# Odd layer: queries and keys projected with the weights stationary instead of the tokens, and the norm's factor of the queries moved into the exponential

## The chip, the cores and the metric

The kernel runs on one core of a Trainium2 chip. The metric is the device time of one launch in microseconds (us). The instruction streams of the core's engines run side by side and meet at semaphores: TensorE (PE in the profile) multiplies, VectorE (DVE) and ScalarE (ACT) do elementwise work, GpSimd (POOL) does little here besides issuing some transfers, and SyncE (SP) issues the large ones.

## The reference

A network over 256 tokens of width 1024, all in float32: layer 0 (even), layer 1 (odd), then a further block with mixture branches, cross attention and a large retrieval layer. Each layer is a gated feed-forward block, a mixer, a second feed-forward block and a gated embedding. The change touches only the mixer of layer 1:

```python
def odd_mixer(h, w_in, b_f, w_out):            # h is rms_norm(x) * gain
    q, k, v, f_logit = split(h @ w_in, ...)     # 16 heads of 64 each, and 16 forget logits
    logc = cumsum(log_sigmoid(f_logit + b_f), axis=1)
    out = fox_attention(q, k, v, logc)          # causal softmax(q k^T / 8 + logc_q - logc_k) v
    return out @ w_out
```

`rms_norm` multiplies each token (row) by its own factor, the reciprocal root of its mean square. That factor commutes with the projection, so the kernel multiplies with raw tokens (times the gain) and applies the factor to the results.

## The kernel before, in words

**Products.** Every weight matrix streams from HBM through `raw`, a ring of three buffers, in units of four blocks of 128 rows by 512 columns (1 MB). ScalarE rounds a unit to `w_hi` (`split_hi`, line 276), VectorE makes the rest `w_lo` (`split_lo`, line 281, or one of its four blocks at a time, `split_lo_part`, line 288). Both must be done two units ahead (`LEAD`); the buffers of unit u are those of unit u+3. Activations lie turned (features on partitions) as `x_hi` and `x_lo`. One product is three matmuls, hi by hi, hi by lo, lo by hi (`product`, lines 321, 322 and 325), with 128 tokens as the stationary operand and 512 weight columns moving, so a unit is 24 matmuls of 512 columns, and its result has tokens on partitions, one bank for each of the two tiles of 128 tokens.

**The odd mixer.** `tensor_odd`, `scalar_odd` and `vector_odd` are the three instruction streams of this stage, written out by hand; `pool_odd` is GpSimd's part. `unit(i)`, i from 0 to 11, projects: n = i // 2 is 0 and 3 for queries of heads 0 to 7 and 8 to 15, 1 and 4 for keys, 2 and 5 for values, two units each, in the banks `PAIRS_C[n]`. The first six units come first, with the forget gate between them (line 1447: logits for all tokens; line 1457: turned back; lines 1565 to 1575: log sigmoid; line 1464: running sums over tokens by a triangular matrix of ones). `out_c` takes a block out of its bank times the norm's factor (`rstd(t)`), ScalarE the first token tile and VectorE the second, into `q_in` and `k_in`, which have 66 columns a head: the two extra ones carry the running sums and ones, so that the scores come with the forget bias. `tensor_turn_c` then turns heads 0 to 7 with 32 transposes (line 328) and `turned_out` copies them to `qt_c` and `kt_c` (lines 891 and 893).

**Attention.** The loop over s in `tensor_odd` has `N_CHAIN` = 21 steps. `Attention` "C0" (heads 0 to 7) runs its steps at s = 0 to 7, "C1" at s = 8 to 15; a step is two heads of one token tile (tile 0, with 128 keys, in the first four, tile 1, with 256, in the last four). At step s TensorE makes scores of step s (line 981), turns the weights of s-2 (line 328) and at odd s multiplies the values of s-5 and s-4 (line 1016). VectorE adds the causal mask (1061), takes the negated maximum (1070), inverts the sums of s-1 (1085), scales its weights (1095) and makes the low part of outputs (1103); ScalarE takes the exponential (1046) with the maximum as its bias. Units 6 to 11 lie in steps 0 to 5, the 32 transposes of heads 8 to 15 in steps 6 to 9 (eight a step), and the first products with `od_out`, the output projection, in steps 10 to 17 (`tensor_begin`) and 16 to 18 (`tensor_begun_rest`).

## Time and profile before

| what | value |
| --- | --- |
| time, median of 3 runs | 2036.18 us (2035.55 to 2036.57) |
| time of the profiled execution | 2035.51 us |
| its span in the profile | 2033.7 us |
| span of the odd mixer's attention loop (steps 0 to 20) | 715.49 to 785.05 us |
| TensorE busy | 2021.6 us (99%) |
| VectorE, ScalarE busy | 1545.1 us (76%), 1076.7 us (53%) |
| TensorE's granted clock | full in all 40 slices |

The profile lists busy time by engine, the chain of work that ended last, groups of instructions, and gives for any stretch its instructions with start and duration. A matmul's duration there holds its way through the array, so matmuls overlap in the records; the pace is the distance from one start to the next. The profiled execution takes 1.81 us more than its span, for what lies around the span.

### The profile page before, as it was taken

What the parts mean: (1) busy time and instruction counts of PE and PEld (TensorE: products, weight loads), DVE (VectorE), ACT (ScalarE), POOL (GpSimd) and SP (SyncE); (2) the same over time, 40 slices, a digit from 0 to 9 for tenths busy, and PEclk for the clock granted to TensorE, in tenths of its full rate; (3) what the DMA queues carried; (4) which work ended last, traced back from release to release, by engine and by line L of the source; (5) the groups of instructions that cost most, each with busy time, mean ns of one, the idle gap of its engine ahead of it and who ended that gap; (6) DMA issues with size and microseconds to landing.
All of it is one profiled execution on the core that took longest, in us unless ns stands there. A gap on an engine that the chain in (4) does not pass through costs nothing.

```text
span 2033.7 us, 26358 instructions
## 1 busy us (share of the span) xinstructions
PE 2021.6 (99%) x10387; PEld 1699.7 (84%) x10387; DVE 1545.1 (76%) x2469; ACT 1076.7 (53%) x1332; POOL 23.3 (1%) x38
## 2 busy tenths in 40 slices
PE   9999999999999999999999999999999999999998
PEld 7888888888888887888888888888888888888887
DVE  7886778876977566887675756999989857677675
ACT  6445764446444556444557556556566654444443
POOL 0000000000000000000000000000000000000000
PEclk9999999999999999999999999999999999999999
DMA  7654345554555442555454535466799998777773
GB/s 264 227 195 169 128 177 192 202 186 169 205 194 199 153 158 110 206 187 194 184 207 150 182 127 205 161 234 228 238 292 288 302 331 318 306 302 280 283 285 114
DMA packets 97033, 433.76 MB, mean 213 GB/s; under 512 B 7728, under 2 KB 41152, under 8 KB 52496
## 3 DMA queue, kind: packets, MB, share of 16 engines
q1 hardware_dynamic: 95584, 426.51, 58.5%
q0 software_dynamic: 1328, 5.58, 0.8%
q8 instruction: 83, 1.36, 0.3%
q14 instruction: 38, 0.31, 0.0%
HBM read 397.46 MB, written 34.60 MB: 212 GB/s over the span
## 4 chain that ended last, share of the span: by engine, by line
PE 97%; DVE 2%; ACT 1%; issue 0%; DMA 0%; POOLq 0%; POOL 0%; DVEq 0%; ACTq 0%
PE banks L321 23%; PE banks L325 23%; PE banks L322 23%; PE banks L2195 13%; PE banks L2198 7%; PE banks L328 3%; PE banks L2418 1%; PE banks L981 1%; PE banks L1016 1%; DVE w_lo L281 1%; DVE arena L662 0%; PE banks L507 0%; PE banks L2258 0%; PE banks L406 0%; ACT arena L1046 0%
## 5 line engine op out<-in xcount | busy, mean ns | idle before, releaser
L281 DVE TENSOR_TENSOR w_lo<-raw,w_hi 128x2048 fp32r<-128x2048 f32 x333 | 761.8, 2290 | 269.8 <-ACT w_hi L276 268.2
L276 ACT ACTIVATE w_hi<-raw 128x2048 fp32r<-128x2048 f32 x335 | 640.4, 1914 | 471.6 <-PE banks L325 451.1
L321 PE MATMUL banks<-w_hi,x_both 128*128 128x512 f32 (+2 forms) x1488 | 581.3, 391 | 0.8 <-ACT x_both L1032 0.4
L325 PE MATMUL banks<-w_hi,x_both 128*128 128x512 f32 (+2 forms) x1488 | 577.2, 388 | 0.0
L322 PE MATMUL banks<-w_lo,x_both 128*128 128x512 f32 (+2 forms) x1488 | 576.9, 388 | 0.0
L321 PEld LDWEIGHTS banks<-w_hi,x_both 128*128 128x128 f32 x1488 | 279.4, 188 | 58.8 <-issue 1.1
L325 PEld LDWEIGHTS banks<-w_hi,x_both 128*128 128x128 f32 x1488 | 279.4, 188 | 56.6
L322 PEld LDWEIGHTS banks<-w_lo,x_both 128*128 128x128 f32 x1488 | 279.5, 188 | 54.9
L321 PE MATMUL banks<-w_hi,a_both 128*128 128x512 f32 x608 | 239.8, 394 | 0.3 <-DVE a_both L1103 0.2
L325 PE MATMUL banks<-w_hi,a_both 128*128 128x512 f32 x608 | 236.9, 390 | 0.0
L322 PE MATMUL banks<-w_lo,a_both 128*128 128x512 f32 x608 | 236.8, 389 | 0.0
L2195 PE MATMUL banks<-x_both,w_hi 128*128 128x512 f32 x640 | 203.8, 400 | 0.0
L662 DVE STREAM_TRANSPOSE arena<-mid 32x128 f32<-32x128 f32 x640 | 193.6, 302 | 9.1
L2195 PE MATMUL banks<-a_both,w_hi 128*128 128x512 f32 x512 | 160.8, 395 | 0.0
L2198 PEld LDWEIGHTS banks<-x_both,w_lo 128*128 128x128 f32 x640 | 120.3, 188 | 28.3
L321 PEld LDWEIGHTS banks<-w_hi,a_both 128*128 128x128 f32 x608 | 114.2, 188 | 25.1 <-issue 1.7
L325 PEld LDWEIGHTS banks<-w_hi,a_both 128*128 128x128 f32 x608 | 114.1, 188 | 23.9
L322 PEld LDWEIGHTS banks<-w_lo,a_both 128*128 128x128 f32 x608 | 114.3, 188 | 22.6
L2198 PE MATMUL banks<-x_both,w_lo 128*128 128x256 f32 x640 | 126.0, 278 | 0.0
L2198 PEld LDWEIGHTS banks<-a_both,w_lo 128*128 128x128 f32 x512 | 96.2, 188 | 22.7
L2198 PE MATMUL banks<-a_both,w_lo 128*128 128x256 f32 x512 | 100.6, 278 | 0.0
L2195 PEld LDWEIGHTS banks<-x_both,w_hi 128*128 128x128 f32 x640 | 97.4, 189 | 0.1
(238 smaller groups left out, 1674.1 us busy)
## 6 DMA issues: line engine op xcount, KB each, us to landing
raw<-in_w SPq DMA_DIRECT2D x337, 1024.0 KB, 4.8
parked_t<-arena SPq DMA_DIRECT2D x32, 512.0 KB, 9.5
arena<-parked_t SPq DMA_DIRECT2D x8, 2048.0 KB, 10.1
arena<-parked_a SPq DMA_DIRECT2D x32, 512.0 KB, 5.8
parked_a<-one_i SPq DMA_DIRECT2D x21, 512.0 KB, 7.6
parked_a<-mid SPq DMA_DIRECT2D x11, 512.0 KB, 7.6
raw<-in_w SPq DMA_DIRECT2D x12, 256.0 KB, 7.1
one_i<-in_alibi POOLq DMA_DIRECT2D x1, 1024.0 KB, 6.3
```

Source lines behind the costliest of these rows:

```text
L276: act.activation(w_hi[:, u % RING, :, :], raw[:, u % RING, :, :], ACT.Copy).then_inc(*act_done.mark("w_hi", u))
L281: e.tensor_tensor(w_lo[:, u % RING, :, :], raw[:, u % RING, :, :], f32(w_hi[:, u % RING, :, :]), ALU.subtract).then_inc(*dve_done.mark("w_ ...
L321: pe.matmul(out, hi, w_hi[:, s, b, 0:width], start=start, stop=False)
L322: pe.matmul(out, hi, w_lo[:, s, b, 0:width], start=False, stop=False)
L325: return pe.matmul(out, lo, w_hi[:, s, b, 0:width], start=False, stop=stop)
L328: return pe.transpose(out, src, ident[0:src.shape[0], 0:src.shape[0]])
L662: last = dve.transpose(dst[:, :, :, q, :], src[:, :, :, o, :])
L981: last = pe.matmul(bank[b][:, j * nk:(j + 1) * nk], self.q(h0 + j, n), self.k(h0 + j)[:, k0:k0 + nk], start=True, stop=not self.masks)
L1016: last = pe.matmul(out, self.v(rh + j, tiles[i]), self.ext_at(r)[:, (j * len(tiles) + i) * P:(j * len(tiles) + i + 1) * P], start=i == 0, ...
L2195: pe.matmul(out[:, :], w_hi[:, s, b, at:at + P], source(k).rearrange("p s t -> p (s t)"), start=k == 0, stop=False)
L2198: last = pe.matmul(out[:, 0:T], w_lo[:, s, b, at:at + P], source(k)[:, 0, :], start=False, stop=k == KC - 1)
L2418: last = pe.matmul(bank[banks[j // 4]][:, j % 4 * P:(j % 4 + 1) * P], hot_i[:, slot, j // 2, :, j % 2], hot_j[:, slot, 1 + k, j // 2, :, j ...
```

## The change

Queries and keys (n = 0, 1, 3, 4) are projected with the weights as the stationary operand and 256 tokens moving (`tensor_turned_unit`): four groups of 128 weight columns, three matmuls each, 48 matmuls of 256 columns a unit. The result comes with head features on partitions, two heads in each half bank, so nothing is turned. Keys need the norm's factor along the free axis: two transposes make `rstd_row`, VectorE multiplies it in (`keys_c_out`). Queries are only copied times 1/8 by ScalarE (`queries_c_out`); their factor is the exponential's `scale`, the maximum is multiplied by it as well, and the query side of the running sums is divided by it. The sums are made as rows of 16 heads, and three transfers that GpSimd issues (`pool_sums`) put them into partitions 64 and 65 of `qt_c` and `kt_c`. Units 6 to 9 now hold keys and then queries of heads 8 to 15 (`stored`), units 10 and 11 are spread over steps 4 to 7 by token tile, and the splits for `od_out` are spread over steps 5 to 14.

```diff
...
+o0 = first["od_in"]
+stored[o0 + 6:o0 + 10] = [o0 + 8, o0 + 9, o0 + 6, o0 + 7]
...
+def tensor_turned_unit(pe, u, ks, pair, ready=None, between=None, name=None):
+    s = u % RING
+    for k in ks:
+        b = k - ks[0]
+        if between and 2 * b == len(ks):
+            between()
+        lo_made = ready(k) if ready else None
+        for i, (weights, tokens) in enumerate(((w_hi, x_hi), (w_lo, x_hi), (w_hi, x_lo))):
+            if i == 2 and lo_made:
+                pe.wait_ge(*lo_made)
+            for g in range(4):
+                last = pe.matmul(bank[pair[g // 2]][:, g % 2 * T:(g % 2 + 1) * T], weights[:, s, b, g * P:(g + 1) * P],
+                                 tokens[:, k, :], start=k == 0 and i == 0 and g % 2 == 0, stop=k == KC - 1 and i == 2,
+                                 skip_group_check=True)
+                if i == 2 and b == len(ks) - 1 and g % 2:
+                    last.then_inc(*pe_done.mark("unit", u, g // 2))
+                    if name:
+                        pe_done.also("block", *name, g // 2)
...
             last = act.activation(self.ex_at(s)[:, j * nk:(j + 1) * nk], self.soft(s)[:, j, :], ACT.Exp,
-                                  bias=self.col(1, s)[:, j:j + 1], accum_out=self.col(2, s)[:, j:j + 1])
+                                  bias=self.col(1, s)[:, j:j + 1], accum_out=self.col(2, s)[:, j:j + 1],
+                                  scale=self.scale(self.steps[s][0]) if self.scale else 1.0)
...
             dve.tensor_reduce(self.col(1, s), self.soft(s), AX, ALU.max, negate=True).then_inc(
-                *dve_done.mark("low" if sink is None else "max", key, s))
+                *dve_done.mark("low" if sink is None and not self.scale else "max", key, s))
+            if self.scale:
+                dve.wait_ge(*dve_done["max", key, s])
+                dve.tensor_scalar(self.col(1, s), self.col(1, s), self.scale(n), None,
+                                  ALU.mult).then_inc(*dve_done.mark("low", key, s))
...
-q_in, k_in = view(0, NT, HEADS_C, WC), view(2112, NT, HEADS_C, WC)
+rstd_row, sum_rows = view(0, T), view(256, 3, T)[0:HEADS_C, :, :]
...
-                     diagonal=True, base=8 * half, more=view(6272, 2, BLK))
+                     diagonal=True, base=8 * half, more=view(6272, 2, BLK), scale=lambda n: rstd(n))
...
-    i = 2 * (j % 4)
-    src, name, scale, dst = ((q_in, f"qc{half}", SC, qt_c), (k_in, f"kc{half}", 1.0, kt_c))[j // 4]
-    return (lambda t, x: src[:, t, 8 * half + x, :]), name, i, j % 4, scale, dst[:, 8 * half:8 * half + 8, :]
...
 def tensor_odd(pe, prev, hand):
     o0 = first["od_in"]
...
-            pe.wait_ge(*act_done["c", n - 2])
-            pe.wait_ge(*dve_done["c", n - 2])
-        tensor_unit(pe, u, x_at(), KC, range(k0, k0 + 4), PAIRS_C[n], BLK,
-                    ready=(lambda k: begin_lift(pe, "mix1", k)) if n == 0 else None,
-                    between=(lambda: tensor_normed(pe, "mix1", prev, 1, MIX1_BANKS)) if i == 0 else None,
-                    name=("c", n) if k0 else None)
+        name = ("c", n) if k0 else None
+        if tiles[0] == 0:
+            take(pe, u)
+            if n >= 2 and not k0:
+                if n - 2 in KEYS_C + VALUES_C:
+                    pe.wait_ge(*dve_done["c", n - 2])
+                if n - 2 in QUERIES_C + VALUES_C:
+                    pe.wait_ge(*act_done["c", n - 2])
+        if n in VALUES_C:
+            tensor_unit(pe, u, x_at(), KC, range(k0, k0 + 4), PAIRS_C[n], BLK, name=name, tiles=tiles)
+        else:
+            tensor_turned_unit(pe, u, range(k0, k0 + 4), PAIRS_C[n],
+                               ready=(lambda k: begin_lift(pe, "mix1", k)) if n == 0 else None,
+                               between=(lambda: tensor_normed(pe, "mix1", prev, 1, MIX1_BANKS)) if i == 0 else None,
+                               name=name)
     unit(0)
...
     last.then_inc(*pe_done.mark("forget", 0))
+    pe.wait_ge(*pool_done["rstd", "mix1"])
+    for t in range(NT):
+        last = transpose_to(pe, bank[2][:, t * P:(t + 1) * P], rstd(t).broadcast_to([P, P]))
...
-            last = pe.matmul(bank[0][:, n * 16:(n + 1) * 16], upto[:, s, n * P:(n + 1) * P], lf[:, s, :],
-                             start=s == 0, stop=s == n)
+    for s in range(NT):
+        last = pe.matmul(bank[0][0:HEADS_C, s * P:T], lf[:, s, :], upto[:, s, s * P:T], start=s == 0, stop=s == NT - 1,
+                         skip_group_check=True)
     last.then_inc(*pe_done.mark("forget", 2))
     unit(5)
-    tensor_turn_c(pe)
+    pe.wait_ge(*act_done["c", 0])
...
+    pe.wait_ge(*act_done["rstd_row"])
+    pe.wait_ge(sums_moved, 48)
     for s in range(N_CHAIN):
-        if s < 4:
-            pe.wait_ge(*(act_done, dve_done)[s % 2]["turned", "kc0", 2 * s])
         if s == 5:
             pe.wait_ge(*act_done["c", 4])
-            pe.wait_ge(*dve_done["c", 4])
-        if 8 <= s < 12:
-            pe.wait_ge(*act_done["turned", "qc1", 2 * (s - 8)])
-            pe.wait_ge(*dve_done["turned", "kc1", 2 * (s - 8)])
         if s in (N_CHAIN - 5, N_CHAIN - 4, N_CHAIN - 3):
             tensor_begun_rest(pe, "mix1", first["od_out"] + 1, "C1", 0, s - N_CHAIN + 5)
         att_c[1].tensor_step(pe, s - 8)
         att_c[0].tensor_step(pe, s)
-        if s < 6:
+        if s < 4:
             unit(6 + s)
-        if 6 <= s < 10:
-            if s == 6:
+        elif s < 8:
+            unit(8 + s // 2, (s % 2,))
+        if BEGIN + 1 <= s < BEGIN + 9:
+            if s == BEGIN + 1:
                 pe.wait_ge(*act_done["c", 5])
                 pe.wait_ge(*dve_done["c", 5])
-            for j in (s - 6, s - 2):
-                src, name, i, _, _, _ = turn_c(1, j)
-                free = [((act_done, dve_done)[j // 4], ("turned", name, i - 2))] if s > 6 else ()
-                tensor_turn(pe, name, src, WC, i, 2, 6 + j // 4, free)
-        if BEGIN + 1 <= s < BEGIN + 9:
-            if s == BEGIN + 1:
-                pe.wait_ge(*act_done["turned", "qc1", 6])
-                pe.wait_ge(*dve_done["turned", "kc1", 6])
-            tensor_begin(pe, first["od_out"], "C0", s - BEGIN - 1)
+            tensor_begin(pe, first["od_out"], "C0", s - BEGIN - 1, by_parts=True)
     tensor_begun_rest(pe, "mix1", first["od_out"] + 1, "C1", 0, UB - 1)
...
+def turned_c(dst, n, b):
...
+    for r in range(2):
+        yield dst[0:DC, h0 + r:h0 + 4:2, :], psum[64 * r:64 * r + 64, :, :], rstd_row[64 * r:64 * r + 64, :]
+def queries_c_out(act, n, bs=(0, 1)):
+    for b in bs:
+        act.wait_ge(*pe_done["block", "c", n, b])
+        for place, psum, _ in turned_c(qt_c, n, b):
+            last = act.activation(place, psum, ACT.Copy, scale=SC)
+    last.then_inc(*act_done.mark("c", n))
+def keys_c_out(dve, n, bs=(0, 1)):
+    for b in bs:
+        dve.wait_ge(*pe_done["block", "c", n, b])
+        for place, psum, row in turned_c(kt_c, n, b):
+            last = dve.tensor_tensor(place, psum, row.unsqueeze(1).broadcast_to([DC, 2, T]), ALU.mult)
+    last.then_inc(*dve_done.mark("c", n))
 def scalar_odd(act, prev, hand):
...
+    act.wait_ge(*pe_done["rstd_row"])
+    act.activation(rstd_row, bank[2][:, 0:T], ACT.Copy).then_inc(*act_done.mark("rstd_row"))
+    queries_c_out(act, 0)
     split_hi(act, o0 + 3 + LEAD)
     act.wait_ge(*dve_done["forget", "below"])
...
-        _, name, i, b, scale, dst = turn_c(0, j)
-        turned_out(act, 0, name, i, whole(dst, i, 2, WC), b, scale)
+    values_c_out(act, 0, 2)
     for s in range(N_CHAIN):
         att_c[0].scalar_step(act, s)
         att_c[1].scalar_step(act, s - 8)
-        if s < 6:
-            split_hi(act, o0 + 6 + s + LEAD)
-            if s % 2:
-                out_c(act, 0, 3 + s // 2)
-        if 6 <= s < 10:
-            _, name, i, _, scale, dst = turn_c(1, s - 6)
-            turned_out(act, 0, name, i, whole(dst, i, 2, WC), 6, scale)
+        if s == 4:
+            queries_c_out(act, 4)
+        if s in SPLIT_C:
+            split_hi(act, o0 + SPLIT_C[s] + LEAD)
+        if s == 8:
+            values_c_out(act, 0, 5)
         if s == N_CHAIN - 3:
             split_hi(act, first["od_out"] + LEAD)
     scalar_to_h(act, first["od_out"], KC, hand, ahead=1)
...
     split_lo(dve, o0 + 2 + LEAD)
-    out_c(dve, 1, 0)
+    dve.wait_ge(*act_done["rstd_row"])
...
-    out_c(dve, 1, 1)
+    keys_c_out(dve, 1)
     dve.wait_ge(*pe_done["forget", 2])
-    sums = shaped(bank[0][:, 0:NT * HEADS_C], NT, HEADS_C, 1)
-    dve.tensor_scalar(q_in[:, :, :, DC + 1:], sums, 1.0 / SC, None, ALU.mult).then_inc(*dve_done.mark("forget", "q"))
-    dve.tensor_scalar(k_in[:, :, :, DC:DC + 1], sums, -1.0, None, ALU.mult).then_inc(*dve_done.mark("forget", "k"))
+    sums = bank[0][0:HEADS_C, 0:T]
+    dve.wait_ge(*dve_done["forget", "inverse"])
+    dve.tensor_tensor(sum_rows[:, 0, :], sums, sum_rows[:, 2, :], ALU.mult).then_inc(*dve_done.mark("forget", "sums"))
+    dve.tensor_scalar(sum_rows[:, 1, :], sums, -1.0, None, ALU.mult).then_inc(*dve_done.mark("forget", "sums"))
...
-        _, name, i, b, scale, dst = turn_c(0, j)
-        turned_out(dve, 1, name, i, whole(dst, i, 2, WC), b, scale)
+    values_c_out(dve, 1, 2)
     for s in range(N_CHAIN):
         att_c[1].vector_step(dve, s - 8)
         att_c[0].vector_step(dve, s)
-        if s < 6:
-            split_lo(dve, o0 + 6 + s + LEAD)
-            if s % 2:
-                out_c(dve, 1, 3 + s // 2)
+        if s in (2, 3):
+            keys_c_out(dve, 3, (s - 2,))
+        if s < 4:
+            split_lo(dve, o0 + SPLIT_C[s] + LEAD)
         if 6 <= s < 10:
-            _, name, i, _, scale, dst = turn_c(1, s - 2)
-            turned_out(dve, 1, name, i, whole(dst, i, 2, WC), 7, scale)
+            split_lo_part(dve, first["od_out"], s - 6)
+        if 11 <= s < 15:
+            split_lo_part(dve, first["od_out"] + 1, s - 11)
+        if s == 8:
+            values_c_out(dve, 1, 5)
         if s == N_CHAIN - 2:
             split_lo(dve, first["od_out"] + LEAD)
...
-    pool.memset(q_in[:, :, :, DC:DC + 1], 1.0 / SC)
-    pool.memset(k_in[:, :, :, DC + 1:], 1.0).then_inc(*pool_done.mark("cleared", "odd"))
+def pool_sums(pool):
+    pool.wait_ge(*dve_done["a_lo", "ffa1", NFC - 1])
+    pool.wait_ge(*pool_done["rstd", "mix1"])
+    pool.memset(view(8320, 2 * HEADS_C * T)[DC:WC, :], 1.0).then_inc(*pool_done.mark("ones", "odd"))
+    pool.wait_ge(*pool_done["ones", "odd"])
+    pool.wait_ge(*dve_done["forget", "sums"])
+    pool.dma_start(qt_c[DC:DC + 1, :, :], sum_rows[:, 2, :]).then_inc(sums_moved, 16)
+    pool.dma_start(qt_c[DC + 1:WC, :, :], sum_rows[:, 0, :]).then_inc(sums_moved, 16)
+    pool.dma_start(kt_c[DC:DC + 1, :, :], sum_rows[:, 1, :]).then_inc(sums_moved, 16)
```

## Rows read from the trace of the kernel before

**Rows 1.** The page's head and its first part: busy us, share, instructions.
```profile
span 2033.7 us, 26358 instructions
PE 2021.6 (99%) x10387; PEld 1699.7 (84%) x10387; DVE 1545.1 (76%) x2469; ACT 1076.7 (53%) x1332; POOL 23.3 (1%) x38
```

**Rows 2.** The page's fourth part, the chain that ended last, by engine.
```profile
PE 97%; DVE 2%; ACT 1%; issue 0%; DMA 0%; POOLq 0%; POOL 0%; DVEq 0%; ACTq 0%
```

**Rows 3.** Windows of the loop: us, busy by engine, granted clock, DMA share, GB/s.
```profile
739.64:753.57 13.93, 13.93 (x69) 11.32 (x68) 9.12 (x14) 7.32 (x15) 0.00 (x0) 1.00 0.44 152
753.57:758.71 5.14, 5.14 (x41) 4.33 (x40) 4.72 (x14) 2.80 (x8) 0.00 (x0) 1.00 0.56 204
758.71:764.04 5.33, 5.13 (x50) 4.33 (x49) 4.94 (x16) 4.78 (x19) 0.00 (x0) 1.00 0.00 0
764.04:778.36 14.32, 13.90 (x93) 10.56 (x92) 11.35 (x37) 9.47 (x37) 0.00 (x0) 1.00 0.01 2
```

**Rows 4.** Timeline of TensorE in the odd mixer: start, us, instructions.
```profile
705.88 0.74 PE L1464 MATMUL banks<-one_i,consts_sb 128*128 128x16 f32 x6
712.00 3.65 PE L328 MATMUL banks<-consts_sb,arena 128*66 128x128 f32 x32
...
783.24 0.40 PE L321 MATMUL banks<-w_hi,x_both 128*128 128x512 f32 x1
```

**Rows 5.** Timeline of TensorE at the kernel's end, 512 and 256 columns.
```profile
2019.67 0.39 PE L2569 MATMUL banks<-w_lo,x_both 128*128 128x512 f32 x1
...
2024.66 0.39 PE L2570 MATMUL banks<-w_hi,x_both 128*128 128x512 f32 x1
2024.89 0.28 PE L2568 MATMUL banks<-w_hi,x_both 128*128 128x256 f32 x1
...
2027.64 0.28 PE L2570 MATMUL banks<-w_hi,x_both 128*128 128x256 f32 x1
```

**Rows 6.** Timeline of VectorE: unit 5's split, then step 8 of the loop.
```profile
703.24 2.29 DVE L281 TENSOR_TENSOR w_lo<-raw,w_hi 128x2048 fp32r<-128x2048 f32 x1
...
759.81 0.42 DVE L1061 TENSOR_TENSOR banks<-banks,consts_sb 128x256 f32<-128x256 f32 x1
760.26 0.42 DVE L1070 TENSOR_REDUCE stat<-banks 128x2 f32<-128x256 f32 x1
760.61 0.15 DVE L1085 RECIPROCAL stat<-stat 128x2 f32<-128x2 f32 x1
760.80 0.62 DVE L1095 TENSOR_SCALAR one_i<-one_i,stat 128x256 f32<-128x256 f32 x2
761.33 0.48 DVE L1103 TENSOR_TENSOR a_both<-banks,a_both 128x128 fp32r<-128x128 f32 x2
761.72 0.68 DVE L893 TENSOR_SCALAR arena<-banks 66x512 f32<-66x512 f32 x1
```

**Rows 7.** Groups of VectorE, 683 to 800 us: maximum, sum out of a bank.
```profile
L1070 DVE TENSOR_REDUCE stat<-banks 128x2 f32<-128x512 f32 x8 | 5.5, 692 | 0.3
...
L588 DVE TENSOR_TENSOR h<-banks,h 128x512 f32<-128x512 f32 x3 | 2.0, 685 | 0.7 <-PE banks L325 0.7
```

**Rows 8.** Groups of VectorE, 240 to 300 us (even layer): one block's split.
```profile
L288 DVE TENSOR_TENSOR w_lo<-raw,w_hi 128x512 fp32r<-128x512 f32 x8 | 5.5, 684 | 0.0
```

**Rows 9.** Timeline of ScalarE, step 4 of the loop.
```profile
741.90 0.47 ACT L1046 ACTIVATE one_i<-banks,stat 128x256 f32<-128x256 f32 x1 [0.60 <-DVE stat L1070]
...
742.82 1.91 ACT L276 ACTIVATE w_hi<-raw 128x2048 fp32r<-128x2048 f32 x1
```

**Rows 10.** Groups of ScalarE, 683 to 800 us: a head pair out of a bank.
```profile
L891 ACT ACTIVATE arena<-banks 66x512 f32<-66x512 f32 x8 | 4.7, 592 | 3.3 <-PE banks L328 3.3
```

**Rows 11.** Timeline of GpSimd: it issues a small transfer.
```profile
502.48 0.58 POOL L1615 DMA_DIRECT2D one_i<-in_w_f  x1
```

**Rows 12.** The DMA view: GpSimd's small transfers, KB, us from issue to landing.
```profile
small<-in_sinks POOLq DMA_DIRECT2D x1, 4.0 KB, 6.6
one_i<-in_b_f POOLq DMA_DIRECT2D x1, 8.0 KB, 3.2
```

More of the change, by code:

```diff
@@ L510, in tensor_plain_unit, with tensor_unit @@
             pe_done.also("used", u)
-        def tensor_unit(pe, u, operand, chunks, ks, pair, width, base=0, ready=None, between=None, name=None):
+        def tensor_unit(pe, u, operand, chunks, ks, pair, width, base=0, ready=None, between=None, name=None, tiles=(0, 1)):
             hi, lo = operand
             s = u % RING
-            for t in range(NT):
+            for t in tiles:
                 if t == 1 and between:
@@ L1416, in tensor_turn_c @@
-        def tensor_turn_c(pe):
-            pe.wait_ge(*dve_done["forget", "k"])
-            pe.wait_ge(*act_done["c", 1])
-            pe.wait_ge(*dve_done["c", 1])
-            for j in range(8):
-                src, name, i, b, _, _ = turn_c(0, j)
-                free = [((act_done, dve_done)[j % 2], ("turned", turn_c(0, j - 4)[1], i))] if j >= 4 else ()
-                tensor_turn(pe, name, src, WC, i, 2, b, free)
         MIX1_BANKS = (0, 2, 1, 3)
+        QUERIES_C, KEYS_C, VALUES_C = (0, 4), (1, 3), (2, 5)
@@ L1453, in tensor_odd @@
             last.then_inc(*pe_done.mark("forget", 0))
+            pe.wait_ge(*pool_done["rstd", "mix1"])
+            for t in range(NT):
+                last = transpose_to(pe, bank[2][:, t * P:(t + 1) * P], rstd(t).broadcast_to([P, P]))
+            last.then_inc(*pe_done.mark("rstd_row"))
             unit(3)
@@ L1555, in vector_odd @@
             vector_normed(dve, "mix1", 1, "mix1", MIX1_BANKS)
-            dve.wait_ge(*pool_done["cleared", "odd"])
             split_lo(dve, o0 + 1 + LEAD)
             split_lo(dve, o0 + 2 + LEAD)
-            out_c(dve, 1, 0)
+            dve.wait_ge(*act_done["rstd_row"])
+            dve.reciprocal(sum_rows[:, 2, :], rstd_row[0:HEADS_C, :]).then_inc(*dve_done.mark("forget", "inverse"))
             dve.wait_ge(*pe_done["forget", 0])
@@ L2876, in pool_program @@
             pool_root(pool, "mix1", 0)
+            pool_sums(pool)
             pool_root(pool, "ffb1", 0)
```

35 lines of the change are left out of this document (13 added, 22 removed).

## The prediction, made before the changed kernel ran

> **What bounds the kernel now.** I read the page first. TensorE is busy for 99% of the span [rows 1] and holds 97% of the chain that ended last [rows 2]; so what changes the time is what TensorE executes, and where it comes to wait. But "busy" hides short waits, since a matmul's record is longer than its pace. So I took the timeline of the odd mixer and measured paces, from one start to the next. At 512 columns: 22 distances from 2019.67 to 2024.66, 0.2268 us each [rows 5]. Outside the loop the stage runs at this pace without a gap. Inside, I cut the loop at steps 4, 6, 8, 10 and 16 [rows 3]. In steps 8 and 9 VectorE is busy 4.94 of 5.33 us, in steps 10 to 15 11.35 of 14.32: there TensorE has little to do and VectorE is nearly a second bound, while in steps 4 and 5, with a unit each, it has room (9.12 of 13.93).
>
> **The change on TensorE, term by term.**
>
> (a) *Turns of heads 0 to 7 go.* The 32 transposes start at 712.00; the record of 3.65 holds the last one's way through the array (some 0.16 more than its pace), so 3.49 us, 0.109 each [rows 4]. They are dense and wait for nothing: -3.49.
>
> (b) *Turns of heads 8 to 15 go,* eight a step in steps 6 to 9, 0.87 each. In steps 6 and 7 TensorE was nearly dense (5.14 us of them): -1.75. Those of steps 8 and 9 are in term (g).
>
> (c) *Eight units in 256 columns.* 48 matmuls replace 24. The sum for the retrieval layer ends with exactly this shape, hi, lo, hi, each with its own 128x128 stationary operand: 23 distances from 2024.89 to 2027.64, 0.1196 each [rows 5]. A unit then takes 5.74 instead of 5.44 us; with eight units +2.4, and with rounding of the rows (0.120 and 0.2267) up to 2.56. I take +2.5. Below, the cost can't fall under zero (half of 0.2268 is 0.1134, the columns are the same).
> Beside it, the Trainium skill (TensorE: Matmul & The Clock Gate, section "LDWEIGHTS (loading the stationary operand)") gives a load of 128 columns some 107 ns, and its section "The mechanism" lets a load overlap a matmul only when the row groups differ. By that a 256-column matmul would take some 0.213 us; the trace disagrees, at 0.1196.
>
> (d) *Small ones.* Two transposes for `rstd_row` (0.22 and a change of operand, some 0.1). The running sums take 384 moving columns in two passes instead of six short matmuls; those took from 705.88 for about 0.6 [rows 4], the new ones by estimate 0.65. Together +0.35.
>
> (e) *A new wait before step 0, for the three transfers.* TensorE reaches the sums' matmul at 705.88 + 4 units' 0.3 + 0.3 = 707.4, leaves it at 708.1 and has unit 5 to cover the rest: until 713.5. VectorE begins unit 5's split at 703.24 [rows 6], later by what TensorE is later, 1.5 us, so 704.8 to 707.0. Behind it is now `keys_c_out(1)`, four products out of a bank, 0.685 long [rows 7], at a pace of 0.60: until 709.4. Only then the two operations on the sums, each about as long as a mask (0.42 [rows 6]): 710.2. GpSimd then issues three transfers, 0.58 apart [rows 11]: the third at 711.4. A small one lands 3.2 us after its issue [rows 12]: 714.6 to 714.9. TensorE has waited since 713.5: +1.4. From below 0 (it is covered if landing takes 2 us); from above, 6.6, the slowest small landing [rows 12], makes it +4.5. I take the near row, the 8 KB one. Behind the wait stand all attention steps and units 6 to 11.
>
> (f) *A new wait at step 5, for queries of heads 8 to 15.* Their unit ends with step 3. ScalarE takes them out only after the exponential of step 4. That began 2.26 us after step 4 did (741.90 against 739.64 [rows 3, 9]); the maximum's new factor makes it 2.5 (below), the pair lasts 0.92 (until 742.82 [rows 9]), and four copies follow, 0.592 long [rows 10], at a pace of about 0.49: 5.5 after the step's start. TensorE comes to step 5 earlier: steps 4 and 5 took 13.93 with two units of 5.44, so 3.05 is attention, some 1.1 of it in step 4, and half a unit is 2.72: 3.8. So +1.7. Before, this wait had a whole unit as cover. Bounds: 0.5 to 2.5. Keys need no such wait: VectorE takes them out in steps 2 and 3.
>
> (g) *Steps 8 to 17: VectorE.* There it loses the turned copies (two, 0.68 long [rows 6], 0.60 at pace) and gets: six blocks' splits for `od_out`, 0.684 long [rows 8], 0.60 at pace, 3.6; the last values, 0.65; and for each of C1's eight steps the maximum's factor. That is not only a 0.15 us operation: the reduce must end first (0.46 instead of 0.35 from start to start [rows 6]) and the small one adds 0.11, so 0.23 a step, 1.8. Net +4.9. VectorE was busy 4.94 + 11.35 = 16.3 in steps 8 to 15 [rows 3]; 21.2 is more than the 19.65 these steps took. Step by step, with mask 0.45, maximum 0.46 or 0.73 (0.692 long at 256 keys [rows 7]), factor 0.11, inverse 0.19, scaling 0.53 or 0.40, outputs 0.39 [rows 6], VectorE needs 3.4, 2.2, 2.0, 2.2, 2.9, 2.6, 3.0 and 2.0 us, begins 0.6 after step 8 does and waits once for scores (0.8). It releases C1's seventh weights 21.8 after step 8's start; TensorE then has 0.44, a product with switching 0.8, another 0.7, a turn 0.44, values 1.03 and 0.8 until step 18: 26.2. Before, step 18 began at 783.24 [rows 4], 24.5 after step 8. So +1.7, the missing 1.75 of turns already in it. Bounds: -1.75 if VectorE keeps up, +3 if its waits fall badly.
>
> The inverse of the factors (`reciprocal` of 256 elements) lies before the gate's copy, with several us of room; GpSimd's larger memset ends long before the sums; the weights' transfers keep their order and room. Each at nothing; a late one would show as a wait of `w_lo` on raw data.
>
> **The sum:** -3.49 - 1.75 + 2.5 + 0.35 + 1.4 + 1.7 + 1.7 = +2.4. On the profiled execution's 2035.51 (span 2033.7 and 1.81 around it) that is 2037.9; the median lies 0.67 above that execution, so 2038.6. A measurement of this kernel tells about 0.2%, 4.07 us, from no change.
>
> **Rivals.**
> *All covered.* Landing is quick, ScalarE is early, VectorE keeps up: -3.49 - 3.49 + 2.5 + 0.35 = -4.1, 2032.1. For it: the parts and half units are smaller grains, and VectorE has idle time before step 8. Against: each wait's row-by-row account. 0.15, half of it over the bound of 0.2%.
> *The transfers are late.* Right after the sums VectorE starts two whole splits, 4.4 us of work with both inputs in SBUF. If GpSimd can't prepare its transfers beside them, the third is issued at 715.8 instead of 711.4 and lands at 719: +4.1 over (e), in all +6.5, 2042.7, slower. It decides from a last landing at 716.6 on (the sum's 2.4 leaves 1.7 to 0.2%). Against: small landings of 3.2 us. 0.2.
> [...]
> *A load does not hide under 256 columns* in this order of banks: 384 matmuls at twice 0.1134 instead of 0.120: +41, 2078. Rows 5 speak against. 0.02. By the Trainium skill's sections named in (c) it would be so, at a price of 384 times 0.213 less 0.120, an estimate of +36.
>
> **How the numbers follow.** The forecast has 0.6, its own range 2036 to 2041. Faster by over 0.2%: half of the first rival and a little of the rest, 0.11. Slower: most of the second, the third, and the forecast's upper tail, 0.23. Same: 0.66. The range for 8 in 10 takes in the part of the first rival above 2033 and the second up to its price: 2033.0 to 2042.7.
>
> **What would show it.** 384 matmuls of 256 columns at 0.120. Between unit 5 and step 0 a gap of about 1.4 us on TensorE ended by a transfer; another before step 5 ended by ScalarE's copy; from step 8 on VectorE almost without idle time and turns waiting for its scaling. Wrong if step 0 starts at 713.5 or beyond 716.6, if step 8 starts much before 759.4 (758.71 [rows 3] and the terms up to (f), +0.7), or if it takes less than 24.5 us from there to step 18.

## The result and the profile after

The changed kernel takes 2040.07 us, the median of 21 runs (2038.43 to 2042.38); the kernel before takes 2036.06 us on the same chips (21 runs, 2035.21 to 2036.57). The ratio is 1.0021, with a 95% interval of 1.0015 to 1.0027: 4.0 us slower, at the edge of the 0.2% that can be told from no change. The forecast was 2038.6 us with an own range of 2036 to 2041. The profiled execution took 2042.38 us, the slowest of the 21, so its trace shows the worst case.

The head and first part of the page after, and the chain of work that ended last by engine (compare [rows 1, 2]):

```profile
span 2040.6 us, 26628 instructions
PE 2021.0 (99%) x10515; PEld 1704.1 (84%) x10515; DVE 1548.4 (76%) x2488; ACT 1078.1 (53%) x1329; POOL 31.5 (2%) x40
...
PE 95%; DVE 3%; ACT 1%; DMA 1%; issue 1%; SPq 0%; POOL 0%; POOLq 0%; DVEq 0%; ACTq 0%
```

TensorE is busy as long as before, while the span is 6.9 us longer: what it saved in work came back as waiting, and 2 points of the chain went to other engines. Which waits these are, the view of waits says, of the changed kernel from 676 to 800 us (engine and line, what it waited for, us in total, times, longest):

```profile
PE banks L333 <- DVE one_i L1127: 4.2, 7, 1.2
...
PE banks L1008 <- ACT arena L1540: 2.1, 1, 2.1
...
PE banks L1008 <- DMA arena<-arena: 0.5, 1, 0.5
```

Line 1008 is the scores (981 before): step 5 waits for ScalarE's copy of the queries (1540), step 0 for the transfers of the sums. Line 333 is the turn of the weights, which waits for VectorE's scaling (1127) seven times in steps 9 to 16. Those are the three places of the terms (f), (e) and (g). TensorE's timeline, changed kernel, of the first products, of step 0, of step 5 and of what follows it, of step 8 and of step 18:

```profile
676.01 0.64 PE L546 MATMUL banks<-x_both,w_hi 128*128 128x256 f32 x4
676.48 0.64 PE L546 MATMUL banks<-x_both,w_lo 128*128 128x256 f32 x4
...
714.40 0.39 PE L330 MATMUL banks<-w_hi,x_both 128*128 128x512 f32 x1
715.29 0.68 PE L1008 MATMUL banks<-arena 66*128 66x128 f32 x4 [0.50 <-DMA arena<-arena]
...
740.59 1.03 PE L1008 MATMUL banks<-arena 66*128 66x256 f32 x4
...
744.20 0.39 PE L330 MATMUL banks<-w_hi,x_both 128*128 128x512 f32 x1
746.66 2.00 PE L1008 MATMUL banks<-arena 66*128 66x256 f32 x4 [2.07 <-ACT arena L1540]
...
751.09 0.63 PE L330 MATMUL banks<-w_hi,x_both 128*128 128x512 f32 x1
751.52 0.63 PE L326 MATMUL banks<-w_hi,x_both 128*128 128x512 f32 x1
...
763.46 0.61 PE L1008 MATMUL banks<-arena 66*128 66x128 f32 x4
...
790.04 0.40 PE L326 MATMUL banks<-w_hi,x_both 128*128 128x512 f32 x1
```

Four matmuls of 256 columns take 0.47 to 0.48 us, so 0.12 each. The last matmul ahead of a wait ends its pace 0.23 after its start: 0.66 us of waiting before step 0 (714.63 to 715.29), 2.2 before step 5 (744.43 to 746.66). The rows behind step 5 are new: 751.09 and 751.52 are 0.43 us apart where 512 columns had 0.227 [rows 5]. The same place in windows of 2 us (us, busy by engine, granted clock, DMA share, GB/s):

```profile
744.00:746.00 2.00, 0.58 (x3) 0.16 (x1) 0.00 (x0) 1.98 (x5) 0.00 (x0) 1.00 0.71 299
746.00:748.00 2.00, 1.34 (x3) 1.10 (x4) 0.00 (x0) 0.59 (x1) 0.00 (x0) 0.69 0.00 0
748.00:750.00 2.00, 2.00 (x12) 1.17 (x10) 1.23 (x3) 0.38 (x1) 0.00 (x0) 0.50 0.03 8
750.00:752.00 2.00, 2.00 (x7) 1.55 (x6) 0.80 (x4) 1.84 (x5) 0.00 (x0) 0.50 0.00 0
752.00:754.00 2.00, 2.00 (x7) 1.59 (x6) 0.00 (x0) 1.49 (x3) 0.00 (x0) 0.60 0.00 0
754.00:756.00 2.00, 2.00 (x13) 1.71 (x12) 0.37 (x1) 0.00 (x0) 0.00 (x0) 1.00 0.00 0
```

TensorE idles in the first and until 746.66, and then the granted clock is 0.50, the lower of the two levels (1.2 instead of 2.4 GHz), until 753.6 or so, while TensorE is busy again. That is in no term of the prediction. The odd mixer begins anywhere from 674.8 to 676.3 us in these traces, behind code that is the same in all of them; so I measure from its first matmul on, by the starts of steps 0, 4, 8 and 18, in us:

| stretch | before | after | e1 | e5 | e6 |
| --- | --- | --- | --- | --- | --- |
| to step 0 | 40.33 | 39.28 | 39.29 | 39.30 | 38.62 |
| steps 0 to 3 | 24.15 | 25.30 | 25.29 | 25.29 | 25.22 |
| steps 4 to 7 | 19.07 | 22.87 | 17.38 | 17.39 | 17.38 |
| steps 8 to 17 | 24.53 | 26.58 | 26.57 | 24.30 | 23.58 |
| sum | 108.08 | 114.03 | 108.53 | 106.28 | 104.80 |

(e1, e5 and e6 are three of the experiments below.) Of the 5.95 us between the first two columns, 3.80 lie in steps 4 to 7. The terms give there -1.75 for turns and +2.2 for the wait, +0.45; the other 3.35 us are the lower clock.

How often does the clock fall? Each run has its mean granted clock. In the kernel before, the runs that stand beside the experiments have 0.999 or 1.000, and those of 0.999 are no slower; two more, of 2891.57 and 2893.32 us at a clock of 0.654, are in a slow state and count in no comparison. In the changed kernel 6 of the 21 runs have 1.000 and took 2038.43 to 2039.21 us, 4 have 0.999 and took 2039.66 to 2040.63, and 11 have 0.998 or 0.997 and took 2039.70 to 2042.38. So the change costs some 2.7 us net where the clock holds, which is what the forecast added up (+2.4), and up to 3.6 more where the clock falls.

### The profile page after: what moved, and what is told of

It reads as the page before. It is cut to its first block, busy times and chain, and to the rows that moved or that the text cites. A ratio compares the mean times of both kernels' runs of the same rounds, so it can differ in the third digit from the quotient of the medians.

```text
span 2040.6 us, 26628 instructions
## 1 busy us (share of the span) xinstructions
PE 2021.0 (99%) x10515; PEld 1704.1 (84%) x10515; DVE 1548.4 (76%) x2488; ACT 1078.1 (53%) x1329; POOL 31.5 (2%) x40
## 4 chain that ended last, share of the span: by engine, by line
PE 95%; DVE 3%; ACT 1%; DMA 1%; issue 1%; SPq 0%; POOL 0%; POOLq 0%; DVEq 0%; ACTq 0%
PE banks L326 22%; PE banks L330 22%; PE banks L327 22%; PE banks L2238 13%; PE banks L2241 7%; PE banks L546 2%; PE banks L333 2%; PE banks L2461 1%; PE banks L1008 1%; PE banks L1043 1%; DVE w_lo L286 1%; DVE arena L689 0%; PE banks L512 0%; DMA h<-in_x 0%; PE banks L2301 0%
## 5 line engine op out<-in xcount | busy, mean ns | idle before, releaser
L326 PE MATMUL banks<-w_hi,x_both 128*128 128x512 f32 (+2 forms) x1424 | 556.8, 391 | 0.8 <-ACT x_both L1059 0.4
L330 PE MATMUL banks<-w_hi,x_both 128*128 128x512 f32 (+2 forms) x1424 | 552.6, 388 | 0.0
L327 PE MATMUL banks<-w_lo,x_both 128*128 128x512 f32 (+2 forms) x1424 | 552.5, 388 | 0.0
L326 PEld LDWEIGHTS banks<-w_hi,x_both 128*128 128x128 f32 x1424 | 267.7, 188 | 57.2 <-issue 1.8
L330 PEld LDWEIGHTS banks<-w_hi,x_both 128*128 128x128 f32 x1424 | 267.7, 188 | 54.6
L327 PEld LDWEIGHTS banks<-w_lo,x_both 128*128 128x128 f32 x1424 | 267.9, 188 | 52.4
```

Of the source, the lines that this page charges most:

```text
L326: pe.matmul(out, hi, w_hi[:, s, b, 0:width], start=start, stop=False)
L327: pe.matmul(out, hi, w_lo[:, s, b, 0:width], start=False, stop=False)
L330: return pe.matmul(out, lo, w_hi[:, s, b, 0:width], start=False, stop=stop)
```

## Experiments

There were ten, each beside runs of the kernel before, whose median was 2035.95 us for the first four (28 runs), 2036.03 for the next four (33), 2035.54 for the last two (18). Every one of them lies within 0.4% of the kernel before; where two kernels are compared, the stretches of the table carry the argument, and the medians only agree with them.

**e1: the queries ahead of ScalarE's step.** Is the wait at step 5 the cause of the clock's fall, and what do both cost?

```diff
             for s in range(N_CHAIN):
-                att_c[0].scalar_step(act, s)
-                att_c[1].scalar_step(act, s - 8)
                 if s == 4:
                     queries_c_out(act, 4)
+                att_c[0].scalar_step(act, s)
+                att_c[1].scalar_step(act, s - 8)
```

> ScalarE takes the queries of heads 8 to 15 out before the exponential of step 4 instead of behind it. Theory: TensorE's 2.2 us wait before step 5 goes, and with it the stretch at the lower clock, so the granted clock is full in every run, the runs lie within about 1.5 us of each other, and the median is 2.2 us below the changed kernel's quick runs (2038.6) and some 4 below its median: 2036 to 2036.5. Rival (the slow clock comes from the 256-column matmuls or from the half units themselves, not from the wait): the wait goes, 2 us are won, but runs still show a clock of 0.997 to 0.999 and spread over 4 us. A second rival (the wait's time turns up again in steps 8 to 17, which VectorE paces): less than 1 us won.

It took 2036.76 us (2035.84 to 2038.41, 11 runs), ratio 1.0005 [0.9996, 1.0014], 3.3 us less than the changed kernel. The theory held in its main part and missed in two numbers: the median is 0.3 above its range, and 2 of 11 runs (2037.91 and 2038.41) still have a clock of 0.998, so that the runs spread over 2.6 us. The wait is gone, steps 4 to 7 take 17.38 us (the table), which is before's 19.07 less 1.69, near the 1.75 of term (b), and the windows behind step 5 show full clock:

```profile
744.00:746.00 2.00, 2.00 (x12) 1.54 (x12) 0.23 (x1) 0.75 (x5) 0.00 (x0) 1.00 0.89 369
746.00:748.00 2.00, 2.00 (x15) 1.55 (x16) 1.80 (x6) 1.14 (x4) 0.00 (x0) 1.00 0.00 0
```

**e2: TensorE kept busy in the wait.** Nine matmuls of 512 columns that nothing uses are put ahead of the wait at step 5, into a bank that is free once the exponential of step 3 has read it; the wait for the queries stays.

```diff
                 if s == 5:
+                    pe.wait_ge(*act_done["exp", "C0", 3])
+                    for _ in range(9):
+                        pe.matmul(bank[1][:, :], x_hi[:, 0, 0:P], w_hi[:, (o0 + 10) % RING, 0, :], start=True, stop=True)
                     pe.wait_ge(*act_done["c", 4])
```

> The changed kernel with nine 512-column matmuls into a free bank ahead of the wait before step 5; their results are overwritten. The wait ends when it did, but TensorE is busy in it. Theory (idle time there lets the clock fall): clock 1.0 in every run, median 2038.5, no run above 2039.5, as the changed kernel's quickest runs. Rival (the pause is harmless and something else lowers the clock): as the changed kernel, median 2040, runs up to 2042.

It took 2039.51 us (2038.11 to 2040.99, 11 runs), ratio 1.0018 [1.0009, 1.0027]. That misses both: the theory wanted a clock of 1.0 in every run and none above 2039.5, and 3 of 11 runs have 0.998. Step 5 starts 6.08 us after step 4, as in the changed kernel (6.07). Its profile keeps the full clock where the changed kernel lost it, but loses it 20 us later. Windows of e2:

```profile
744.00:748.00 4.00, 3.96 (x24) 2.79 (x22) 0.77 (x2) 2.33 (x5) 0.00 (x0) 1.00 0.24 96
...
764.00:768.00 4.00, 2.36 (x14) 1.87 (x15) 3.79 (x15) 2.42 (x11) 0.00 (x0) 0.96 0.18 33
768.00:772.00 4.00, 4.00 (x24) 3.10 (x25) 2.35 (x8) 3.45 (x10) 0.00 (x0) 0.62 0.57 236
```

That the clock holds at step 5 fits the theory, but one trace doesn't show it: 10 of 21 runs of the changed kernel have 0.999 or more with the idle time in it. What the trace does show is a fall without an idle stretch of 2 us: it begins in step 11, behind idle times of 1.17 and 1.01 us for VectorE's scaling in steps 9 and 10, and within one of 0.64. The trace after has these too (1.17, 1.01, 0.63), and its clock stayed full there: the same waits bring a fall in one execution and not in another.

**e3: no factor on the maximum.** It leaves out VectorE's multiplication of the maximum by the queries' factor, so that the exponential gets another bias.

```diff
-                    if self.scale:
-                        dve.wait_ge(*dve_done["max", key, s])
-                        dve.tensor_scalar(self.col(1, s), self.col(1, s), self.scale(n), None,
-                                          ALU.mult).then_inc(*dve_done.mark("low", key, s))
```

> The maximum isn't multiplied by the queries' factor (one VectorE operation and one wait a step less; the softmax then has another shift, which the sum divides out but for rounding). Theory (VectorE paces steps 8 to 17): 8 times 0.23 us come back there, and 0.2 at the wait before step 5: 1.5 to 2 us below the changed kernel. Rival (TensorE's own order paces these steps): under 0.5 us.

It took 2038.22 us (2036.51 to 2040.17, 11 runs), ratio 1.0013 [1.0004, 1.0022], 1.85 less than the changed kernel. Steps 8 to 17 take 24.77 us instead of 26.58: 1.81 for eight factors, 0.23 each, which is term (g)'s price of it. Its wait at step 5 remains (1.8 us by its row) and its clock falls behind it, to 0.50 from 748 to 750 us; 4 of 11 runs have 0.998. The theory's 1.5 to 2 us held.

**e4: the sums ahead of the keys on VectorE.** The two operations on the sums go ahead of `keys_c_out(1)`, so that the transfers of term (e) start earlier.

> VectorE does the two operations on the sums before it takes the keys out of their banks, so the three transfers start some 1.8 us earlier. Theory: the wait of 0.6 us before step 0 goes, 0.4 to 0.7 us won, less than the spread of the runs; in the profile the last transfer lands over 1 us before unit 5 ends. Rival (the transfers land later for another reason, such as GpSimd being held up by VectorE's splits): the wait stays.

This missed, and so did its rival. It took 2041.92 us (2041.35 to 2043.28, 6 runs), ratio 1.0031 [1.0018, 1.0043], slower than the changed kernel. Three timelines of e4: VectorE, GpSimd's issues and TensorE's step 0.

```profile
707.95 0.41 DVE L1613 TENSOR_TENSOR arena<-banks,arena 16x256 f32<-16x256 f32 x1 [1.32 <-PE banks L1493]
...
710.32 0.49 POOL L1661 DMA_DIRECT2D arena<-arena  x1
...
713.23 0.39 PE L330 MATMUL banks<-w_hi,x_both 128*128 128x512 f32 x1
714.55 0.68 PE L1008 MATMUL banks<-arena 66*128 66x128 f32 x4 [0.93 <-DMA arena<-arena]
```

VectorE now stands idle for 1.32 us, since TensorE's sums aren't ready, and what stands behind them on VectorE is later against TensorE. The third transfer is issued at 710.32, 2.9 us before unit 5's last matmul, and still the wait grew from 0.66 to 1.09 us (713.46 to 714.55). In the DMA view of e4 the three transfers take 2.9 us in the median instead of 2.1: a 1 MB unit of weights moves until 711.0, and their own last five packets only after 713. What holds these up isn't shown. The larger loss is at step 5:

```profile
743.20 0.56 ACT L1073 ACTIVATE one_i<-banks,stat,small 128x256 f32<-128x256 f32 x1 [1.67 <-DVE stat L1102]
```

The exponential of step 4 begins 3.34 us after that step (739.86), 0.82 later than in the changed kernel, since VectorE's maximum is later. So TensorE waits 2.9 us before step 5 instead of 2.1, steps 4 to 7 take 23.64 us, and all six runs have a clock of 0.998. An earlier issue bought nothing.

**e5: the splits out of steps 8 to 14.** On top of e1, the splits of `od_out` no longer stand one block to a step in steps 6 to 14:

```diff
-        SPLIT_C = {0: 6, 1: 7, 2: 8, 3: 9, 5: 10, 10: 11}
+        SPLIT_C = {0: 6, 1: 7, 2: 8, 3: 9, 4: 10, 6: 11}
...
-                if 6 <= s < 10:
-                    split_lo_part(dve, first["od_out"], s - 6)
-                if 11 <= s < 15:
-                    split_lo_part(dve, first["od_out"] + 1, s - 11)
+                if s == 5:
+                    for b in range(UB):
+                        split_lo_part(dve, first["od_out"], b)
+                if s in (7, 11):
+                    for b in ((0, 1, 2) if s == 7 else (3,)):
+                        split_lo_part(dve, first["od_out"] + 1, b)
```

> This kernel is the changed one with the queries' copy of step 4 ahead of ScalarE's step, and with the splits of od_out's weights moved: VectorE's parts all stand in steps 5, 7 and 11 and no more one to a step in steps 6 to 14, ScalarE's in steps 4 and 6. If VectorE sets the length of steps 8 to 17 (26.6 us in the profile after, 24.5 before), taking some five parts of 0.60 us out of steps 8 to 10 and 12 to 14 shortens them: 2034.0 to 2035.3 us against 2036.8 of the kernel with the copy alone, TensorE's idle time behind VectorE's sum falls from 4.2 us to under 2.5 us, and the granted clock stays at 1.0 in more of the runs. The rival says that the length comes from the chain from sum to sum over three engines whatever VectorE does beside it: then the time stays within 0.5 us of 2036.8 us and the idle time stays above 3.5 us.

It took 2033.89 us (2033.38 to 2034.32, 11 runs), ratio 0.9990 [0.9981, 0.9999]: 2.9 less than e1. Steps 8 to 17 fell by 2.27 us to 24.30, TensorE's wait for the scaling from 4.2 to 2.3 us, all runs lie within 1 us and none has a clock under 0.999. The theory held, with a median 0.1 below its range.

**e6: the factor's wait hidden, one transfer early.** On top of e5, VectorE's reciprocal stands between the maximum and its factor, and the transfer of the inverses no longer waits for the sums:

```diff
-                    if self.scale:
-                        dve.wait_ge(*dve_done["max", key, s])
-                        dve.tensor_scalar(self.col(1, s), self.col(1, s), self.scale(n), None,
-                                          ALU.mult).then_inc(*dve_done.mark("low", key, s))
...
                     dve.reciprocal(self.col(4, s - 1), self.col(2, s - 1)).then_inc(*dve_done.mark("inverse", key, s - 1))
+                if self.at(s) and self.scale:
+                    dve.wait_ge(*dve_done["max", key, s])
+                    dve.tensor_scalar(self.col(1, s), self.col(1, s), self.scale(n), None,
+                                      ALU.mult).then_inc(*dve_done.mark("low", key, s))
...
+            pool.wait_ge(*dve_done["forget", "inverse"])
+            pool.dma_start(qt_c[DC:DC + 1, :, :], sum_rows[:, 2, :]).then_inc(sums_moved, 16)
             pool.wait_ge(*dve_done["forget", "sums"])
-            pool.dma_start(qt_c[DC:DC + 1, :, :], sum_rows[:, 2, :]).then_inc(sums_moved, 16)
```

> This kernel is the one with the splits moved, with two edits more: VectorE's reciprocal stands between the maximum and its factor, which waits for the maximum, and GpSimd's transfer of the inverses is issued before the sums are there, so that two transfers are left before step 0. If the factor's wait on the maximum costs about 0.12 us in each step that VectorE sets, steps 8 to 17 become 1 us shorter, and the two transfers land about 0.5 us earlier, which takes TensorE's wait before step 0 from 0.66 us to near 0.2 us: 2033.3 to 2034.5 us, which is below the 2036.0 us of the kernel before. The rival says that the exponential, not the maximum, is what a step waits for: then it is within 0.5 us of the kernel with the splits moved.

It took 2032.19 us (2031.85 to 2033.40, 11 runs), ratio 0.9984 [0.9974, 0.9993], 3.8 us less than before and 1.7 less than e5. That is 1.1 below the expected range, while the steps gave less than expected (0.72 instead of 1), so part of it is open: the table explains 1.48 of the 1.7. Even this, the fastest kernel here, is 0.16% faster than before, under the 0.2% that the prediction wants for a difference, though its interval excludes 1. TensorE no longer waits before step 0 (0.68 us in the table's first line), and steps 8 to 17 are 0.72 shorter. The waits of e5, then of e6:

```profile
PE banks L333 <- DVE one_i L1127: 2.3, 4, 1.2
PE banks L1008 <- DMA arena<-arena: 0.5, 1, 0.5
```

```profile
PE banks L333 <- DVE one_i L1127: 1.6, 3, 1.2
```

**e7: e1 without the factor.** It leaves the same multiplication out as e3.

> This kernel is the changed one with the queries' copy ahead of ScalarE's step and without VectorE's multiplication of the maximum by the factor (that factor is left out, so the exponential's bias is another number). The difference to the kernel with the copy alone is the price of that operation where no clock falls: 0.23 us and its wait in each of ten steps that VectorE sets, so 1.5 to 2.3 us less than 2036.8 us, 2034.5 to 2035.3 us. If ScalarE's longer exponentials set the steps instead, it stays within 0.6 us of 2036.8 us.

It took 2034.28 us (2033.77 to 2035.43, 11 runs), ratio 0.9992 [0.9983, 1.0001], 2.5 less than e1. Steps 8 to 17 take 24.74 us, 1.83 less than in e1, the same as e3 gave. The other 0.65 isn't the factor's: without its two runs of a lower clock e1's median is 2036.57, and what is left over lies outside the mixer, whose stretches differ by 1.81 us in the two traces. So the price held, while the median is 0.2 below its range. No run of e7 has a clock under 0.999.

**p1, p2, p3: a pause and nothing else.** To see whether idle time alone lets the clock fall, TensorE waits in step 5, behind its own products, for ScalarE's exponential (p1, in the kernel before), for that and ScalarE's next split (p2, in the kernel before), and for the exponential again in e6 (p3).

```diff
                 att_c[0].tensor_step(pe, s)
+                if s == 5:
+                    pe.wait_ge(*act_done["exp", "C0", 5])
+                    pe.wait_ge(*act_done["w_hi", o0 + 11 + LEAD])   # p2 alone
```

> This is the kernel before with one wait more: in step 5 TensorE waits for ScalarE's exponential of that step before it goes on, and nothing else is changed. It makes an idle stretch of about 2 us at the place where the changed kernel has its own. If such a stretch by itself lets the granted clock fall, the time is 2038 us in the runs that keep the clock and up to 2041 us in the others, the mean granted clock is 0.997 to 0.999 in these, and the windows of 2 us behind the pause show a clock near 0.5. The rival says that the clock falls for something else in the changed kernel (the longer load, the 256 columns): then all runs lie within 1 us of each other, near 2038 us, with a clock of 1.0 behind the pause.

> This is the kernel before with a longer pause: in step 5 TensorE waits for ScalarE's exponential and then for its split of the next weights, which makes an idle stretch of about 3.2 us where the shorter pause had 1.5 us. If the length of the idle stretch is what lets the granted clock fall, most runs show a clock of 0.998 or less, the windows of 2 us behind the pause go to 0.5, and the time is 2041 to 2043 us. If it is something else in the changed kernel, the clock stays at 1.0 and the time is 2036.0 and 3.2 us, 2039.2 us, with a spread of under 1.5 us.

> This is the kernel with all four edits of the schedule, and with a pause put back into step 5: TensorE waits for that step's exponential, about 2.3 us, as long as the changed kernel's wait for the queries. If a pause of this length by itself lets the clock fall at this place, the time is 2036 to 2038 us (2032.2 and 2.3 us, and up to 3 us of half clock), with a clock of 0.998 and windows behind the pause at 0.5. If the clock needs more than this one pause, the time is 2034.5 us with a clock of 0.999 or 1.0.

| kernel | idle row | median (runs), us | over its base | runs with a mean clock of 0.998 or less |
| --- | --- | --- | --- | --- |
| p1 | 1.5 | 2037.54 (2036.62 to 2039.60) | +1.5 | 1 of 11 |
| p3 | 1.9 | 2035.62 (2034.46 to 2036.59) | +3.9 | 6 of 11 |
| p2 | 3.3 | 2041.03 (2040.61 to 2042.18) | +5.5 | 8 of 8 |

The idle rows are these, of the views of waits of p1, p3 and p2, and then of e3 and e4, whose wait at step 5 is of other lengths than the changed kernel's:

```profile
PE banks L321 <- ACT one_i L1046: 1.5, 1, 1.5
PE banks L326 <- ACT one_i L1073: 1.9, 1, 1.9
PE banks L321 <- ACT w_hi L276: 3.3, 1, 3.3
...
PE banks L1008 <- ACT arena L1536: 1.8, 1, 1.8
PE banks L1008 <- ACT arena L1540: 2.9, 1, 2.9
```

The base is the kernel before on the same chip, for p3 e6 by its distance to before (-3.84), and p3's +3.9 falls to +2.8 in the three runs with a clock of 1.000. p1's pause was shorter than expected (1.5 instead of 2) and costs its own length and mostly no more: the rival held better, but for the run of 2039.60. p3 came out just under its range (2036 to 2038), with the clock and the windows as expected. p2 held: its median is 2.2 us beyond its length, and all its runs have the lower clock, with no line of the change in it. Windows of p2:

```profile
748.00:750.00 2.00, 0.00 (x0) 0.00 (x0) 0.98 (x4) 1.67 (x5) 0.00 (x0) 0.90 0.78 279
750.00:752.00 2.00, 0.75 (x2) 0.69 (x3) 0.82 (x1) 1.15 (x1) 0.00 (x0) 0.50 0.52 217
752.00:754.00 2.00, 2.00 (x7) 1.54 (x6) 1.48 (x1) 0.00 (x0) 0.00 (x0) 0.50 0.03 8
754.00:756.00 2.00, 2.00 (x6) 1.62 (x5) 0.00 (x0) 0.00 (x0) 0.00 (x0) 0.50 0.82 205
756.00:758.00 2.00, 2.00 (x9) 1.60 (x8) 0.00 (x0) 1.02 (x3) 0.00 (x0) 0.90 0.76 320
```

and of p3, where the fall is shorter:

```profile
746.00:748.00 2.00, 1.33 (x5) 1.10 (x6) 2.00 (x4) 0.95 (x5) 0.00 (x0) 0.86 0.00 0
748.00:750.00 2.00, 2.00 (x6) 1.57 (x5) 0.30 (x1) 0.00 (x0) 0.00 (x0) 0.50 0.28 53
750.00:752.00 2.00, 2.00 (x9) 1.58 (x8) 0.00 (x0) 0.00 (x0) 0.00 (x0) 0.78 0.93 385
```

So nothing of the change itself is needed for the fall: idle time alone brings it. By idle row the kernels stand in order: 1.5 us, 1 of 11 runs with 0.998 or less; 1.8 (e3), 4 of 11; 1.9 (p3), 6 of 11; 2.1 (changed), 11 of 21; 2.9 (e4), 6 of 6; 3.3 (p2), 8 of 8.

How long the lower clock lasts can be added up from the windows: some 3.4 us in the traces of e2, e3 and p3, some 6.8 us in those of the changed kernel, e4 and p2. In steps 4 to 7, where e1 takes 17.38 us without a fall, this costs 1.6 us beyond the wait in e3 and 3.2 in e4. So a fall costs about half of the time that it lasts while TensorE is busy.

## Why the prediction was right, and what it lacked

The sum of +2.4 us was right for the executions that keep the clock (2038.43 to 2039.21 against the predicted 2038.6), and the three waits are where it said. That it fits so closely is partly luck: (e) came out 0.7 us smaller, (f) 0.5 and (g) 0.35 larger. The median lies 1.5 us higher because of something that no term held. By its steps:

- **(a), (b), (c), (d)** held. The time to step 0 fell by 1.05 us; -3.49, half of (c), (d) and the measured wait give -1.23. Steps 0 to 3, with four units in 256 columns, grew by 1.15, where half of (c) is 1.25. The rival that a load doesn't hide, +41 us, is out: 384 matmuls at 0.120. (b) was seen once the wait beside it was taken away (e1, -1.69).
- **(e)** was 0.66 instead of 1.4. The sums were done when predicted (711.27 us, with the mixer beginning 0.85 late, 710.4 against 710.2); GpSimd began 0.6 us after them, which no row had shown, and landing took 2.1 instead of 3.2 us; unit 5 also ended 0.3 later than reckoned, which shortens the wait. The errors partly cancel:

```profile
710.87 0.40 DVE L1615 TENSOR_SCALAR arena<-banks 16x256 f32<-16x256 f32 x1
711.20 4.47 DVE L286 TENSOR_TENSOR w_lo<-raw,w_hi 128x2048 fp32r<-128x2048 f32 x2
...
711.87 0.54 POOL L1659 DMA_DIRECT2D arena<-arena  x1 [20.27 <-DVE arena L1615]
712.41 0.49 POOL L1660 DMA_DIRECT2D arena<-arena  x1
712.90 0.49 POOL L1661 DMA_DIRECT2D arena<-arena  x1
```

  The rival that VectorE's splits hold the transfers back is refuted by these rows: three issues of 0.54, 0.49 and 0.49 us go by beside a split of both operands in SBUF, whose end at 715.67 they don't wait for. The Trainium skill (SBUF — State Buffer, section "SBUF: two separate sides", under "Who interferes with whom") says that an operation on two tensors has no two-port mode, and with both inputs in SBUF contends only with a GpSimd instruction that reads SBUF. By that the issues aren't held back either, and the trace agrees.
- **(f)** was 2.2 instead of 1.7. TensorE came 3.84 us after the step's start (predicted 3.8), and the exponential began 2.52 after it (2.5). But the pair lasts 1.10 instead of 0.92, each exponential, now with a scale for each partition, 0.56 long instead of 0.47 [rows 9], and the four copies take 0.60 each (2.39 for four); rows 10 have their length, 0.592, and the pace of 0.49 was the prediction's own guess:

```profile
743.11 0.56 ACT L1073 ACTIVATE one_i<-banks,stat,small 128x256 f32<-128x256 f32 x1 [0.85 <-DVE stat L1102]
...
744.21 2.39 ACT L1540 ACTIVATE arena<-banks 64x512 f32<-64x512 f32 x4
```

- **(g)** was +2.05 instead of +1.7, and its cause is shown: VectorE. Taking the factor away gave 1.8 (e3, e7), moving the splits 2.27 (e5), hiding the factor's wait 0.72 (e6), each without touching TensorE's work. VectorE at step 8, changed kernel (compare [rows 6]):

```profile
764.57 0.42 DVE L1098 TENSOR_REDUCE stat<-banks 128x2 f32<-128x256 f32 x1
765.03 0.23 DVE L1102 TENSOR_SCALAR stat<-stat,small 128x2 f32<-128x2 f32 x1
765.17 0.16 DVE L1117 RECIPROCAL stat<-stat 128x2 f32<-128x2 f32 x1
```

  The reduce takes 0.46 to the next start instead of 0.35, the factor 0.14 (0.11 assumed). The prediction's own sum for these steps was slightly off too: its terms add up to 26.0 us, not 26.2, so it should have said +1.5; 26.58 were measured.
- **What was missing** is a term for TensorE's clock. The prediction priced each new wait at its own length. The wait of 2.2 us before step 5 cost some 3.3 us more in the profiled execution; that is why step 8 began at 763.46, with the mixer 0.85 late, and not near 759.4. The page before showed full clock in all slices, and nothing in it says what a wait would do; the sum needed a range that leaned upward, with (f)'s wait as the place.
- **The first rival, all covered,** gave 2032.1 us. The change as made doesn't reach it, but e6, the same change with four edits of the order, takes 2032.19. That they agree to 0.1 us is luck: by the table e6 wins 3.28 us in this stage, and 1.6 us of waiting are left in it.

What stays open: why the same idle times lower the clock in one execution and not in the next, and why it is gone twice as long in some traces as in others; which idle times lower it in two runs of e1, where the longest is 1.2 us; whether p3's clock falls more often than p1's for its 0.4 us more or for the smaller matmuls ahead of it; and what part of the exponential's 0.09 us is the scale operand, since no run changed it alone.

## What to carry to other kernels

Where TensorE is dense, price a new wait of about 2 us at anything from its own length to two and a half times it (here 2.2 us of waiting and some 3.3 of lower clock), and take it away by order if you can (here one copy ahead of one exponential, 3.3 us). Making its cause a little faster was not enough: e3's wait of 1.8 us still brought the fall in its trace. When a change moves work off the bound, list what the next engine gets in the same steps, and where a nearly full engine has extra work that is due later, put that work in steps where it has room: the 4 us that the change takes off TensorE were all lost to waits, and 3.8 us came back by order alone.
